# Streams' attention in a hybrid encoder step: 288 keys of a stream side by side, in three chunks of 96

## The chip, the core and the metric

The kernel runs on one core of a Trainium2 chip. The metric is the device time of one execution in microseconds, the median of several runs. A core has five engines that run side by side and wait for each other through semaphores: TensorE (matrix products; PE in the profile, its weight loads PEld), VectorE (DVE), ScalarE (ACT), GpSimd (POOL) and SyncE (SP), which here only issues transfers. Sixteen DMA engines move the data.

## The reference

One step of a single-layer encoder, for a prompt of 512 frames (with 16 meta tokens ahead) and for 8 running streams of 16 new frames each. All are projected together into eight parts: h, bg, cg (a gated convolution), q, k, v (attention with 8 heads) and gc, ga (gates). The attention is a difference of two maps. The streams' part, which alone is changed here, is for each head and stream:

```python
k_all = concatenate([cache_k, sk])      # 16 meta rows + 256 past frames + 16 new frames = 288 keys
v_all = concatenate([cache_v, sv])
s = einsum('bqhmd,bkhmd->bhmqk', q, k) * 64 ** -0.5     # two maps m, 64 wide each
p = softmax(s)
a = p[:, :, 0] - lam * p[:, :, 1]
o = einsum('bhqk,bkhd->bqhd', a, v)     # then an RMS norm for each head
```

No key of a stream is masked, as all lie in the past or in the queries' own chunk. Afterwards come the gated merge, a layer norm, a mixture of 32 experts and a second layer norm. The new keys and values are outputs too.

## The kernel before

`project_and_attend` projects and attends; `route` and `run_experts` follow it. The projection goes head by head: for head i there are eight units u = 0 to 7 (h, cg, bg, gc, ga, k, v, q), each a product of all 656 tokens (or the 640 without meta) with 128 weight columns. Every fp32 weight tile is split into a high part (ScalarE, `split`, L554) and a low part (VectorE, `split`, L783), and a unit is 2 halves x 8 k-tiles x 3 products (L349 to L351). The attention of head i - 1 is laid among the units of head i by `body` of TensorE, at L505: scores of the streams behind unit 0, transposes of their probabilities and the first prompt scores behind unit 1, values behind unit 2, the merge behind unit 3, and so on. The heads 2 to 7 run in a hardware loop. In the last turn of the loop (`units` false) there is no projection; the products with the first branch's weights (`branch_product`) stand in place of the units.

The 272 cached keys of the 8 streams are loaded for one head as 17 tiles of 128 rows: two full tiles for each stream (the first 256 keys), and one tile that holds the last 16 cached keys of all 8 streams. `turn_cache` transposes them (L396), and ScalarE (`take_cache`, L617) and VectorE (L866) copy them to `kcT`. The new 16 keys of all streams, another 128, stand in `kT`, as the projection leaves them.

So the scores of one group g of four streams (`sample_scores`, L399) have 512 columns: columns 0 to 255 by four products that each use 32 columns of the array and 32 rows of the result, one for each stream (the form `128*32` in the profile, called tiled in this text), then 128 columns against the last cached keys of all streams and 128 against the new keys of all streams, by two products of the full form `128*128`. In these 256 columns 7 of 8 keys are another stream's; VectorE's `maximum` (L871) adds a mask of -1e30 to them before it takes the maximum, and ScalarE's `exponent` (L626) takes the exponential of 512 columns. `sample_turn` (L414) transposes the probabilities as four tiles of 128 for each of the two groups (L422), `take_probT` copies them on both engines, and `sample_values` (L425) multiplies: for each group eight tiled products (four streams, two tiles, L434), one full product with the last cached rows (L436) and one with the new rows (L437), which are in `v_rows`.

An fp32 product shows as two instructions in the profile, one for each pass.

SP's queue is in order (L243 to L268): in unit u it waits until the low part of an earlier unit's weights is split, loads the weights of unit u, and in unit 6 loads the cached keys and values of this head (L266, L267), for use in the next turn. ScalarE stores the new keys and values of a head to memory in units 6 and 7 (`take_rows`, L647, semaphore `kv_stored`, six transfers a head). VectorE's `lay_out_q` (L971) copies the streams' queries at the end of a head and raises `q_maps_ready`, for which the scores wait.

Of the kernel before, what the change touches and what calls it, by code (L numbers as in the profile page):

```python
# [27 lines left out]
OWN = 2  # L46
LAM_INIT = 0.2
# [15 lines left out]
C_ID, C_SPREAD, C_MASK, C_UPPER = 0, 128, 384, 640  # L63
C_GROUP, C_EXPERT, C_BLOCK, C_FIRST, C_SIGN, C_TOKEN, C_COLUMN = 768, 800, 832, 848, 880, 881, 892
# [3 lines left out]
def constants():  # L68

    c = np.zeros((P, C_END), np.float32)  # L70
    row = np.arange(P)
    c[:, C_ID:C_ID + P] = np.eye(P)
    for g in range(2):

        for r in range(P):
            s, q = 4 * g + r // 32, r % 16
            c[r, C_SPREAD + P * g + 16 * s + q] = 1.0
            c[r, C_MASK + P * g:C_MASK + P * (g + 1)] = np.where(row // 16 == s, 0.0, MASKED)
# [26 lines left out]
def project_and_attend(nc, d, keep):  # L105

    with ExitStack() as ctx:
# [9 lines left out]
        hi_place, lo_place = slab(nc, ctx, "hi_slab", 3 * 17 * P), slab(nc, ctx, "lo_slab", 3 * 9 * P + 2 * T + TOK)  # L117
        ya_hi, ya_lo = hi_place("ya_hi", [P, KT, TOK], F32R, 0), lo_place("ya_lo", [P, KT, TOK], F32R, 0)
        k_cache, v_cache = hi_place("k_cache", [P, 17, P], F32, 0), hi_place("v_cache", [P, 17, P], F32, 17 * P)
        kcT = hi_place("kcT", [P, 17 * P], F32, 34 * P)  # L120
        probT = lo_place("probT", [P, 2, 4 * P], F32, 0)
# [21 lines left out]
        x_rows = [buf[:, 8 * n:8 * n + 8, :].rearrange("p a b -> p (a b)") for buf in (k_cache, v_cache) for n in range(2)]  # L143
        x_rows.append(kcT[:, 0:D])
        meta_rows = kcT[0:META, D:2 * D]
# [16 lines left out]
                 "k_cache_in", "v_cache_in", "t_full", "t_free", "o_full", "o_free", "r_full", "r_free",  # L162
# [49 lines left out]

        @block.sync
        def _(sp):
# [27 lines left out]

            def body(i, units, attend):  # L243
                if not units:
                    for m in range(KT):
                        load_branch(0, m, m % 2)
                    return
                for u, name in enumerate(UNITS):
                    n = NU * i + u
                    src = w_view[:, :, bass.ds(sp.snap(i * P + COL[name]) if not isinstance(i, int) else i * P + COL[name], P)]  # L250

                    wait(sp, s["split_lo"], n - 1)
                    if attend or u > 0:
                        sp.dma_start(w_raw[:, u % 2], src).then_inc(w_in_sem[u % 2], 16)
                    if u == 6:
                        for name, buf, done in (("cache_k", k_cache, "k_cache_in"), ("cache_v", v_cache, "v_cache_in")):
                            srcs = [d[name][0, :, P * t:P * (t + 1), bass.ds(sp.snap(i + 0) if not isinstance(i, int) else i, 1), :]
                                    .rearrange("s p h d -> p s (h d)") for t in range(OWN)]
                            srcs.append(d[name][0, :, OWN * P:CACHED, bass.ds(sp.snap(i + 0) if not isinstance(i, int) else i, 1), :])

                            if isinstance(i, int) and i == 0:
                                sp.wait_ge(s["turned"], TB)
                            else:
                                sp.wait_ge(s["o_full"], fill_o(i, O_ROWS) + 1)
                            for t in range(OWN):
                                sp.dma_start(buf[:, t:OWN * STREAMS:OWN, :], srcs[t]).then_inc(s[done], 16)  # L266
                            sp.dma_start(buf[:, 16, :], srcs[OWN]).then_inc(s[done], 16)  # L267

# [18 lines left out]
        def _(pe):  # L287
# [111 lines left out]
            def sample_scores(i):  # L399

                pe.wait_ge(s["q_maps_ready"], i)
                pe.wait_ge(s["t_free"], fill_t(i, 3))
                pe.wait_ge(s["o_free"], fill_o(i, 2) + 1)

                for g in range(2):
                    for j in range(4):

                        pe.matmul(bank_s[g][32 * j:32 * (j + 1), 0:2 * P], q_maps[:, 4 * g + j, :],
                                  kcT[:, 2 * P * (4 * g + j):2 * P * (4 * g + j + 1)], start=True, stop=True)
                    q_all = q_maps[:, 4 * g:4 * g + 4, :].rearrange("p s c -> p (s c)")  # L410
# [136 lines left out]
        def _(act):  # L547
# [65 lines left out]
            def take_cache_last(i, f):  # L613
                act.wait_ge(s["o_full"], fill_o(i, f // 2) + 1)
                act.copy(kcT[:, 4 * P * f:4 * P * (f + 1)], bank_o[:]).then_inc(s["o_free"], 1)

            def take_cache(i, f):  # L617
                act.wait_ge(s["t_full"], fill_t(i, f // 2) + 1)
                w = P * min(4, 17 - 4 * f)
# [84 lines left out]
            def body(i, units, attend):  # L704
                for u in range(NU):
# [19 lines left out]
                    if attend:  # L725
                        if u == 0:
# [6 lines left out]
                            exponent(i, 0, 4 * P)  # L733
# [45 lines left out]
        def _(v):  # L779
# [80 lines left out]
            def take_cache_last(i):  # L860
                for f in range(0, 5, 2):
                    v.wait_ge(s["t_full"], fill_t(i, f // 2) + 1)
                    w = P * min(4, 17 - 4 * f)
                    v.tensor_copy(kcT[:, 4 * P * f:4 * P * f + w], bank_t[:, 0:w]).then_inc(s["t_free"], 1)

            def take_cache(i):  # L866
                for f in (1, 3):
                    v.wait_ge(s["o_full"], fill_o(i, f // 2) + 1)
                    v.tensor_copy(kcT[:, 4 * P * f:4 * P * (f + 1)], bank_o[:]).then_inc(s["o_free"], 1)
# [23 lines left out]
            def take_probT(i):  # L893
                v.wait_ge(s["t_full"], fill_t(i, T_SAMPLE) + 1)
                v.tensor_copy(probT[:, 0, :], bank_t[:]).then_inc(s["t_free"], 1)
# [75 lines left out]
            def lay_out_q(i):  # L971
                for half in range(2):
                    v.wait_ge(evicted[half], NU * i + 8)
                for m in range(2):
                    r = slice(64 * m, 64 * m + 64)
                    q = qT[r, SEQ:TOK].rearrange("p (s q) -> p s q", q=NEW)
                    last = v.tensor_copy(q_maps[r, :, NEW * m:NEW * (m + 1)], q)
                last.then_inc(s["q_maps_ready"], 1)

            def body(i, units, attend):  # L980
                for u in range(NU):
# [18 lines left out]
                    if attend:  # L1000
                        if u == 0:
# [4 lines left out]
                            maximum(i, 0, 4 * P)  # L1006
# [958 lines left out]
```

## Time and profile before

| | before |
|---|---|
| median of 3 runs | 1183.04 us (1181.91 to 1183.41) |
| span of the profiled execution, first to last instruction | 1179.0 us |
| TensorE busy | 1151.9 us (98%) |
| VectorE busy | 738.6 us (63%) |
| ScalarE busy | 597.0 us (51%) |
| mean transfer rate | 179 GB/s |

The profile is of one execution. Its span leaves out what lies ahead of the first and behind the last instruction, so it is a little shorter than the times of the runs. Products on TensorE are pipelined, and the end of each is modelled: two that follow each other overlap in the rows, and the distance from one start to the next is the better measure of what one costs. Where rows are merged, `x8` counts the instructions and the second number runs from the first start to the last end. A bracket at a row's end is the idle time of the engine ahead of it and what ended that.

### The profile page before, as it was taken

To read this page: it belongs to the slowest core of one execution; us is meant where nothing else is said; L and a number is where in the kernel's file an instruction comes from. 1 tells how busy PE (TensorE), PEld (TensorE's weight loads), DVE (VectorE), ACT (ScalarE), POOL (GpSimd) and SP (SyncE) were. 2 spreads that over 40 slices of the span, in tenths; PEclk is the share of its full clock that TensorE was granted. 3 is DMA by queue.
4 is the path that set the end of the run, shared out by engine and by line. 5 is a ranking of instruction groups with operands and counts; after the bars stand their busy time and mean duration, and the time that the engine had idled before them with its cause. 6 is when DMAs were issued, how large, how long until landed. Compare 5 with 4: busy or idle time off the path is not lost. (4 is left out here: it accounts for less than half of the span.)

```text
span 1179.0 us, 20110 instructions
## 1 busy us (share of the span) xinstructions
PE 1151.9 (98%) x7145; PEld 1021.2 (87%) x7145; DVE 738.6 (63%) x1353; ACT 597.0 (51%) x1007; POOL 87.3 (7%) x91
## 2 busy tenths in 40 slices
PE   8999999999999999999999999899999999999997
PEld 8999999999999999899988999787788888888863
DVE  3326355365454653646555865656999999889945
ACT  3233343433434334343465733313688888888952
POOL 0000000000000000000000000011222222222113
PEclk9999999999999999999999999999999999999999
DMA  6623425325252152432623335722799999999916
GB/s 203 170 78 106 113 64 153 94 58 147 76 151 76 53 151 79 137 94 59 168 73 88 102 103 186 257 90 104 276 372 353 361 357 375 374 368 376 372 60 267
DMA packets 178484, 210.64 MB, mean 179 GB/s; under 512 B 14054, under 2 KB 141543, under 8 KB 178428
## 3 DMA queue, kind: packets, MB, share of 16 engines
q1 hardware_dynamic: 155440, 188.07, 48.2%
q10 hardware_dynamic: 13644, 10.77, 2.9%
q0 software_dynamic: 9344, 11.03, 2.7%
q8 instruction: 37, 0.61, 0.2%
q14 instruction: 19, 0.16, 0.0%
HBM read 200.19 MB, written 32.71 MB: 198 GB/s over the span
## 5 line engine op out<-in xcount | busy, mean ns | idle before, releaser
L349 PE MATMUL bank_u<-x_hi,w_hi 128*128 128x320 f32 (+1 forms) x1024 | 326.6, 319 | 0.4 <-DVE x_lo L788 0.4
L350 PE MATMUL bank_u<-x_lo,w_hi 128*128 128x320 f32 (+1 forms) x1024 | 318.9, 311 | 0.0
L351 PE MATMUL bank_u<-x_hi,w_lo 128*128 128x320 f32 (+1 forms) x1024 | 318.0, 311 | 0.0
L349 PEld LDWEIGHTS bank_u<-x_hi,w_hi 128*128 128x128 f32 x1024 | 192.5, 188 | 8.6 <-issue 7.1
L350 PEld LDWEIGHTS bank_u<-x_lo,w_hi 128*128 128x128 f32 x1024 | 192.9, 188 | 0.0
L351 PEld LDWEIGHTS bank_u<-x_hi,w_lo 128*128 128x128 f32 x1024 | 192.7, 188 | 0.0
L783 DVE TENSOR_TENSOR w_lo<-w_raw,w_hi 128x1024 fp32r<-128x1024 f32 x80 | 97.8, 1222 | 114.7 <-ACT w_hi L554 114.0
L554 ACT CAST w_hi<-w_raw 128x1024 fp32r<-128x1024 f32 x80 | 83.5, 1043 | 42.0 <-issue 28.3
L1550 PE MATMUL banks<-w_hi_space,xT_hi 128*128 128x512 f32 x256 | 102.5, 400 | 0.0
L1552 PE MATMUL banks<-w_hi_space,xT_lo 128*128 128x512 f32 x256 | 99.9, 390 | 0.0
L1551 PE MATMUL banks<-w_lo_space,xT_hi 128*128 128x512 f32 x256 | 99.8, 390 | 0.0
L633 ACT ACTIVATE prob<-bank_s,neg_max 128x512 f32<-128x512 f32 (+4 forms) x80 | 45.7, 572 | 88.0 <-DVE neg_max L884 87.9
L1672 DVE TENSOR_TENSOR w_lo_space<-second_up,w_hi_space 128x1024 fp32r<-128x1024 f32 x64 | 75.5, 1220 | 6.8 <-ACT w_hi_space L1619 6.6
L1672 DVE TENSOR_TENSOR w_lo_space<-first_up,w_hi_space 128x1024 fp32r<-128x1024 f32 x61 | 71.9, 1220 | 8.0 <-ACT w_hi_space L1619 8.0
L1619 ACT CAST w_hi_space<-second_up 128x1024 fp32r<-128x1024 f32 x64 | 64.1, 1048 | 12.9 <-DMA second_up<-in_w_gate_up 9.2
L1272 POOL TENSOR_SCALAR of_block<-const_sb,picks,choice_id 128x32 f32<-128x32 f32 x16 | 7.6, 488 | 796.2 <-DVE picks L1346 796.2
L1619 ACT CAST w_hi_space<-first_up 128x1024 fp32r<-128x1024 f32 x60 | 60.0, 1050 | 12.9 <-DMA first_up<-in_w_gate_up 12.9
L1552 PEld LDWEIGHTS banks<-w_hi_space,xT_lo 128*128 128x128 f32 x256 | 48.1, 188 | 10.3
L1551 PEld LDWEIGHTS banks<-w_lo_space,xT_hi 128*128 128x128 f32 x256 | 48.2, 188 | 9.1
L1550 PEld LDWEIGHTS banks<-w_hi_space,xT_hi 128*128 128x128 f32 x256 | 48.1, 188 | 9.0
L1571 PE MATMUL banks<-w_hi_space,aT_hi 128*128 128x512 f32 x128 | 49.9, 390 | 1.6 <-DVE aT_lo L1696 1.6
L1573 PE MATMUL banks<-w_hi_space,aT_lo 128*128 128x512 f32 x128 | 50.1, 391 | 0.0
(294 smaller groups left out, 2164.4 us busy)
## 6 DMA issues: line engine op xcount, KB each, us to landing
w_raw<-in_w_in SPq DMA_DIRECT2D x64, 512.0 KB, 4.2
first_up<-in_w_gate_up SPq DMA_DIRECT2D x16, 2048.0 KB, 12.4
second_up<-in_w_gate_up SPq DMA_DIRECT2D x16, 2048.0 KB, 12.4
first_down<-in_w_down SPq DMA_DIRECT2D x16, 1024.0 KB, 11.8
second_down<-in_w_down SPq DMA_DIRECT2D x16, 1024.0 KB, 11.5
k_cache<-in_cache_k SPq DMA_DIRECT2D x16, 512.0 KB
v_cache<-in_cache_v SPq DMA_DIRECT2D x16, 512.0 KB
w_raw<-in_w_branch SPq DMA_DIRECT2D x16, 512.0 KB, 4.4
```

The lines of the kernel that those rows point to most:

```text
L349: pe.matmul(out, w_hi[:, u % 2, k, :], x_hi[:, k, cols], start=(k == 0), stop=False)
L350: pe.matmul(out, w_hi[:, u % 2, k, :], x_lo[:, k, cols], start=False, stop=False)
L351: last = pe.matmul(out, w_lo[:, u % 2, k, :], x_hi[:, k, cols], start=False, stop=(k == KT - 1))
L554: act.copy(w_hi[:, u % 2], w_raw[:, u % 2]).then_inc(s["split_hi"], 1)
L783: v.tensor_tensor(w_lo[:, u % 2], w_raw[:, u % 2], w_hi[:, u % 2].bitcast(F32), ALU.subtract).then_inc(s["split_lo"], 1)
L1550: pe.matmul(bank_g[par][:], xT_hi[:, par, k, :], up_hi[:, k, :], start=(k == 0), stop=False)
L1551: pe.matmul(bank_g[par][:], xT_hi[:, par, k, :], up_lo[:, k, :], start=False, stop=False)
L1552: last = pe.matmul(bank_g[par][:], xT_lo[:, par, k, :], up_hi[:, k, :], start=False, stop=(k == KT - 1))
L1571: pe.matmul(bank_d[:, cols], aT_hi[:, k, :], down_hi[:, par, k, cols], start=(k == 0), stop=False)
L1573: last = pe.matmul(bank_d[:, cols], aT_lo[:, k, :], down_hi[:, par, k, cols], start=False, stop=(k == 1))
L1619: act.copy(up_hi[:, 2 * x:2 * x + 2, :], up_raw[par][:, 2 * x:2 * x + 2, :]).then_inc(up_hi_done, 1)
L1672: v.tensor_tensor(up_lo[:, s, :], up_raw[par][:, s, :], up_hi[:, s, :].bitcast(F32), ALU.subtract).then_inc(up_lo_done, 1)
```

## The change

A stream's 288 keys stand together in `kcT`, as [stream, key]: the cached ones are copied to their stream's place (`cache_group`), and VectorE's `lay_out_q` copies the 16 new ones there. The scores are then four tiled products of 288 columns for each group, with no full products and no mask. The probabilities are transposed as three chunks of 96 columns, and the cached values are loaded as three chunks of 96 rows for each stream, the last of 80. The 16 rows that are missing there are the new values; SP reads them back from the output in memory, once the stores of the head have landed (`load_new_values`, ahead of the weights of unit 3, or in the last turn ahead of the third branch weights). The values are 12 tiled products over 96 partitions for each group. The table of constants loses the mask's 256 columns. The core of the diff:

```diff
+KEYS = CACHED + NEW
+VC = 3
+VK = KEYS // VC
+V_LAST = CACHED - (VC - 1) * VK
...
-        k_cache, v_cache = hi_place("k_cache", [P, 17, P], F32, 0), hi_place("v_cache", [P, 17, P], F32, 17 * P)
-        kcT = hi_place("kcT", [P, 17 * P], F32, 34 * P)
-        probT = lo_place("probT", [P, 2, 4 * P], F32, 0)
+        k_cache, v_cache = hi_place("k_cache", [P, 17, P], F32, 0), hi_place("v_cache", [P, VC, STREAMS, P], F32, 17 * P)
+        kcT = hi_place("kcT", [P, STREAMS, KEYS], F32, 17 * P + VC * STREAMS * P)
+        probT = lo_place("probT", [P, 2, VC * P], F32, 0)
...
+        def cache_group(f):
+
+            if f < 4:
+                return kcT[:, 2 * f:2 * f + 2, 0:OWN * P], bank_t[:].rearrange("p (s c) -> p s c", s=2)
+            return kcT[:, :, OWN * P:CACHED], bank_t[:, 0:P].rearrange("p (s c) -> p s c", s=STREAMS)
...
+            def load_new_values(i):
+
+                head = i - 1 if isinstance(i, int) else sp.snap(i - 1)
+                sp.wait_ge(s["kv_stored"], 96 * i)
+                sp.dma_start(v_cache[V_LAST:VK, VC - 1, :, :],
+                             d["new_v_sample"][0, :, :, bass.ds(head, 1), :].rearrange("s q h d -> q s (h d)")).then_inc(s["v_new_in"], 16)
+
             def body(i, units, attend):
                 if not units:
                     for m in range(KT):
+                        if m == 2:
+                            load_new_values(i)
                         load_branch(0, m, m % 2)
...
+                    if attend and u == 3:
+                        load_new_values(i)
                     wait(sp, s["split_lo"], n - 1)
                     if attend or u > 0:
                         sp.dma_start(w_raw[:, u % 2], src).then_inc(w_in_sem[u % 2], 16)
...
-                        for name, buf, done in (("cache_k", k_cache, "k_cache_in"), ("cache_v", v_cache, "v_cache_in")):
-                            srcs = [d[name][0, :, P * t:P * (t + 1), bass.ds(sp.snap(i + 0) if not isinstance(i, int) else i, 1), :]
-                                    .rearrange("s p h d -> p s (h d)") for t in range(OWN)]
-                            srcs.append(d[name][0, :, OWN * P:CACHED, bass.ds(sp.snap(i + 0) if not isinstance(i, int) else i, 1), :])
-
-                            if isinstance(i, int) and i == 0:
-                                sp.wait_ge(s["turned"], TB)
-                            else:
-                                sp.wait_ge(s["o_full"], fill_o(i, O_ROWS) + 1)
-                            for t in range(OWN):
-                                sp.dma_start(buf[:, t:OWN * STREAMS:OWN, :], srcs[t]).then_inc(s[done], 16)
-                            sp.dma_start(buf[:, 16, :], srcs[OWN]).then_inc(s[done], 16)
+                        part = lambda name, lo, hi: d[name][0, :, lo:hi, bass.ds(sp.snap(i + 0) if not isinstance(i, int) else i, 1), :]
+                        if isinstance(i, int) and i == 0:
+                            sp.wait_ge(s["turned"], TB)
+                        else:
+                            sp.wait_ge(s["o_full"], fill_o(i, O_ROWS) + 1)
+                        for t in range(OWN):
+                            src = part("cache_k", P * t, P * (t + 1)).rearrange("s p h d -> p s (h d)")
+                            sp.dma_start(k_cache[:, t:OWN * STREAMS:OWN, :], src).then_inc(s["k_cache_in"], 16)
+                        sp.dma_start(k_cache[:, 16, :], part("cache_k", OWN * P, CACHED)).then_inc(s["k_cache_in"], 16)
+                        for c in range(VC):
+                            rows = VK if c < VC - 1 else V_LAST
+                            src = part("cache_v", VK * c, VK * c + rows).rearrange("s p h d -> p s (h d)")
+                            sp.dma_start(v_cache[0:rows, c, :, :], src).then_inc(s["v_cache_in"], 16)
...
-                        pe.matmul(bank_s[g][32 * j:32 * (j + 1), 0:2 * P], q_maps[:, 4 * g + j, :],
-                                  kcT[:, 2 * P * (4 * g + j):2 * P * (4 * g + j + 1)], start=True, stop=True)
-                    q_all = q_maps[:, 4 * g:4 * g + 4, :].rearrange("p s c -> p (s c)")
-                    pe.matmul(bank_s[g][:, 2 * P:3 * P], q_all, kcT[:, 16 * P:17 * P], start=True, stop=True)
-                    pe.matmul(bank_s[g][:, 3 * P:4 * P], q_all, kT[:, META + SEQ:T], start=True, stop=True).then_inc(scores[g], 1)
+                        last = pe.matmul(bank_s[g][32 * j:32 * (j + 1), 0:KEYS], q_maps[:, 4 * g + j, :], kcT[:, 4 * g + j, :], start=True, stop=True)
+                    last.then_inc(scores[g], 1)
...
-                    for t in range(4):
-                        last = pe.transpose(bank[:, P * t:P * (t + 1)], prob[:, g, P * t:P * (t + 1)], ident)
+                    for c in range(VC):
+                        last = pe.transpose(bank[0:VK, P * c:P * (c + 1)], prob[:, g, VK * c:VK * (c + 1)], ident)
...
+                pe.wait_ge(s["v_new_in"], 16 * i)
                 pe.wait_ge(s["t_free"], fill_t(i, T_SAMPLE) + 1)
                 pe.wait_ge(s["o_free"], fill_o(i, O_ROWS) + 1)
                 for g in range(2):
                     cols = slice(P * g, P * (g + 1))
-                    for t in range(OWN):
+                    for c in range(VC):
                         for j in range(4):
-                            pe.matmul(bank_o[32 * j:32 * (j + 1), cols], probT[:, g, P * t + 32 * j:P * t + 32 * (j + 1)],
-                                      v_cache[:, OWN * (4 * g + j) + t, :], start=(t == 0), stop=False)
-                    pe.matmul(bank_o[:, cols], probT[:, g, 2 * P:3 * P], v_cache[:, 16, :], start=False, stop=False)
-                    last = pe.matmul(bank_o[:, cols], probT[:, g, 3 * P:4 * P], v_rows[:, 4, :], start=False, stop=True)
+                            last = pe.matmul(bank_o[32 * j:32 * (j + 1), cols], probT[0:VK, g, P * c + 32 * j:P * c + 32 * (j + 1)],
+                                             v_cache[0:VK, c, 4 * g + j, :], start=(c == 0), stop=(c == VC - 1))
...
-                act.copy(kcT[:, 4 * P * f:4 * P * f + w], bank_t[:, 0:w]).then_inc(s["t_free"], 1)
+                act.copy(*cache_group(f)).then_inc(s["t_free"], 1)
...
-                act.copy(probT[:, 1, :], bank_o[:]).then_inc(s["o_free"], 1)
+                act.copy(probT[0:VK, 1, :], bank_o[0:VK, 0:VC * P]).then_inc(s["o_free"], 1)
...
-                    if n == 0:
-                        v.tensor_tensor(bank_s[m][:, 2 * P:4 * P].rearrange("p (x c) -> p x c", x=2),
-                                        bank_s[m][:, 2 * P:4 * P].rearrange("p (x c) -> p x c", x=2),
-                                        const[:, C_MASK + P * m:C_MASK + P * (m + 1)].rearrange("p (x c) -> p x c", x=1).to_broadcast((P, 2, P)), ALU.add)
-                    else:
+                    if n > 0:
 
                         v.memset(bank_s[m][0:CHUNK, w - CHUNK:w], MASKED)
-                    v.drain()
+                        v.drain()
                     v.tensor_reduce(neg_max[:, m:m + 1], bank_s[m][:, 0:w], AX.X, ALU.max)
...
-                    last = v.tensor_copy(q_maps[r, :, NEW * m:NEW * (m + 1)], q)
+                    v.tensor_copy(q_maps[r, :, NEW * m:NEW * (m + 1)], q)
+                last = v.tensor_copy(kcT[:, :, CACHED:KEYS], kT[:, META + SEQ:T].rearrange("p (s q) -> p s q", q=NEW))
                 last.then_inc(s["q_maps_ready"], 1)
```

## Rows read from the trace of the kernel before

**Rows 1.** Busy time by stretch: PE, PEld, DVE, ACT, POOL, granted clock, DMA share, GB/s.
```profile
226.00:302.00 76.00, 75.84 (x540) 69.84 (x538) 39.41 (x90) 29.96 (x68) 0.00 (x0) 1.00 0.37 102
830.00:1120.00 290.00, 286.73 (x1398) 241.14 (x1397) 267.94 (x304) 249.06 (x336) 62.98 (x60) 1.00 0.96 358
```
**Rows 2.** Timeline of TensorE, scores of one head: start, us from first to last, instructions merged.
```profile
158.77 0.64 PE L408 MATMUL bank_s<-kcT,q_maps 128*32 128x256 f32 x8
159.34 0.49 PE L411 MATMUL bank_s<-kcT,q_maps 128*128 128x128 f32 x2
...
159.98 0.64 PE L408 MATMUL bank_s<-kcT,q_maps 128*32 128x256 f32 x8
...
161.25 0.31 PE L350 MATMUL bank_u<-x_lo,w_hi 128*128 128x328 f32 x1
161.40 0.31 PE L351 MATMUL bank_u<-x_hi,w_lo 128*128 128x328 f32 x1
```
**Rows 3.** Timeline of TensorE: transposes of probabilities, and narrow transposes elsewhere.
```profile
168.32 0.60 PE L422 MATMUL bank_t<-const_sb,prob 128*128 128x128 f32 x4
...
604.02 1.04 PE L502 MATMUL bank_u<-const_sb,u_last 128*18 128x128 f32 x8
```
**Rows 4.** Timeline of TensorE, values of the same head and what follows them.
```profile
176.98 0.64 PE L434 MATMUL bank_o<-v_cache,probT 128*32 128x128 f32 x16
...
178.19 0.64 PE L434 MATMUL bank_o<-v_cache,probT 128*32 128x128 f32 x16
178.77 0.49 PE L436 MATMUL bank_o<-v_cache,probT 128*128 128x128 f32 x2
...
179.32 0.27 PE L463 MATMUL bank_t<-const_sb,mix 128*128 128x128 f32 x1
179.43 0.27 PE L464 MATMUL bank_t<-const_sb,mix 128*32 128x128 f32 x1
...
180.29 0.42 PE L349 MATMUL bank_u<-x_hi,w_hi 128*128 128x320 f32 x1
```
**Rows 5.** Timeline of TensorE: a full product over 96 partitions.
```profile
213.12 0.40 PE L471 MATMUL bank_o<-mixT_meta,v_meta 96*128 96x512 f32 x1
213.36 1.02 PE L473 MATMUL bank_o<-w_out_raw,v_rows 128*128 128x512 f32 x2
```
**Rows 6.** Timeline of TensorE's weight loads at the second group of values.
```profile
178.19 0.38 PEld L434 LDWEIGHTS bank_o<-v_cache,probT 128*32 128x32 f32 x16
```
**Rows 7.** Last store of a head, its landing time (view of DMAs), the next weight load.
```profile
151.98 0.53 ACTq L664 DMA_DIRECT2D out_new_v_sample<-v_rows  x1
...
out_new_v_sample<-v_rows ACTq DMA_DIRECT2D x8, 64.0 KB, 2.2
...
155.25 0.37 SPq L254 DMA_DIRECT2D w_raw<-in_w_in  x1
```
**Rows 8.** Timeline of VectorE in unit 2: mixed map, eviction of bg.
```profile
176.59 0.37 DVE L929 SCALAR_TENSOR_TENSOR mix<-prob,inv,mix 128x144 f32<-128x144 f32 x1
...
178.01 0.88 DVE L857 TENSOR_TENSOR yc<-bank_u,conv 128x320 f32 x2
```
**Rows 9.** Timelines of VectorE and TensorE at the scores of the last head.
```profile
617.14 0.43 DVE L875 TENSOR_TENSOR bank_s<-bank_s,const_sb 128x256 f32<-128x256 f32 x1
617.64 0.69 DVE L882 TENSOR_REDUCE neg_max<-bank_s 128x1 f32<-128x512 f32 x1
...
619.86 0.89 DVE L955 TENSOR_TENSOR yc<-bank_u,gate 128x320 f32<-128x320 f32 x2
...
620.49 0.39 PE L365 MATMUL bank_u<-x_hi,w_hi 128*128 128x320 f32 x1 [0.97 <-DVE yc L955]
```
**Rows 10.** Groups by line and shape: count, busy us, mean ns, idle before.
```profile
L882 DVE TENSOR_REDUCE neg_max<-bank_s 128x1 f32<-128x272 f32 x16 | 7.1, 442 | 1.2
...
L562 ACT CAST x_hi<-bank_t 128x128 fp32r<-128x128 f32 x1 | 0.3, 271 | 0.0
...
L620 ACT COPY kcT<-bank_t 128x128 f32<-128x128 f32 x7 | 1.9, 267 | 15.5 <-PE bank_t L396 15.5
```

More of the change, by code:

```diff
@@ L60 @@
 NU = len(UNITS)
-C_ID, C_SPREAD, C_MASK, C_UPPER = 0, 128, 384, 640
-C_GROUP, C_EXPERT, C_BLOCK, C_FIRST, C_SIGN, C_TOKEN, C_COLUMN = 768, 800, 832, 848, 880, 881, 892
+C_ID, C_SPREAD, C_UPPER = 0, 128, 384
+C_GROUP, C_EXPERT, C_BLOCK, C_FIRST, C_SIGN, C_TOKEN, C_COLUMN = 512, 544, 576, 592, 624, 625, 636
 C_END = C_COLUMN + P
@@ L77, in constants @@
             c[r, C_SPREAD + P * g + 16 * s + q] = 1.0
-            c[r, C_MASK + P * g:C_MASK + P * (g + 1)] = np.where(row // 16 == s, 0.0, MASKED)
     c[:, C_UPPER:C_UPPER + P] = row[:, None] < row[None, :]
@@ L115, in project_and_attend @@
         w_hi, w_lo = sb("w_hi", [P, 2, KT, P], F32R), sb("w_lo", [P, 2, KT, P], F32R)
-        hi_place, lo_place = slab(nc, ctx, "hi_slab", 3 * 17 * P), slab(nc, ctx, "lo_slab", 3 * 9 * P + 2 * T + TOK)
+        hi_place, lo_place = slab(nc, ctx, "hi_slab", 17 * P + VC * STREAMS * P + STREAMS * KEYS), slab(nc, ctx, "lo_slab", 3 * 9 * P + 2 * T + TOK)
         ya_hi, ya_lo = hi_place("ya_hi", [P, KT, TOK], F32R, 0), lo_place("ya_lo", [P, KT, TOK], F32R, 0)
-        k_cache, v_cache = hi_place("k_cache", [P, 17, P], F32, 0), hi_place("v_cache", [P, 17, P], F32, 17 * P)
-        kcT = hi_place("kcT", [P, 17 * P], F32, 34 * P)
-        probT = lo_place("probT", [P, 2, 4 * P], F32, 0)
+        k_cache, v_cache = hi_place("k_cache", [P, 17, P], F32, 0), hi_place("v_cache", [P, VC, STREAMS, P], F32, 17 * P)
+        kcT = hi_place("kcT", [P, STREAMS, KEYS], F32, 17 * P + VC * STREAMS * P)
+        probT = lo_place("probT", [P, 2, VC * P], F32, 0)
         at = 3 * 9 * P
@@ L141, in project_and_attend @@
         lam_in, lam_tmp = sb("lam_in", [P, 256]), sb("lam_tmp", [P, 64])
-        x_rows = [buf[:, 8 * n:8 * n + 8, :].rearrange("p a b -> p (a b)") for buf in (k_cache, v_cache) for n in range(2)]
-        x_rows.append(kcT[:, 0:D])
-        meta_rows = kcT[0:META, D:2 * D]
+        flat = [k_cache[:].rearrange("p a b -> p (a b)"), v_cache[:].rearrange("p c s d -> p (c s d)"), kcT[:].rearrange("p s k -> p (s k)")]
+        x_rows = [buf[:, D * n:D * (n + 1)] for buf in flat[0:2] for n in range(2)]
+        x_rows.append(flat[2][:, 0:D])
+        meta_rows = flat[2][0:META, D:2 * D]
         state_rows = mixT[0:20, 0:2, :].rearrange("p a b -> p (a b)")
@@ L161, in project_and_attend @@
                  "turned", "turned_hi", "turned_lo", "meta_turned", "meta_hi", "meta_lo", "state_turned", "hist_done", "split_hi", "split_lo", "half_done", "hist_ready",
-                 "k_cache_in", "v_cache_in", "t_full", "t_free", "o_full", "o_free", "r_full", "r_free",
+                 "k_cache_in", "v_cache_in", "v_new_in", "t_full", "t_free", "o_full", "o_free", "r_full", "r_free",
                  "max_ready0", "max_ready1", "exp_done0", "exp_done1", "scores0", "scores1", "mix_ready",
@@ L614, in take_cache_last @@
                 act.wait_ge(s["o_full"], fill_o(i, f // 2) + 1)
-                act.copy(kcT[:, 4 * P * f:4 * P * (f + 1)], bank_o[:]).then_inc(s["o_free"], 1)
+                act.copy(kcT[:, 2 * f:2 * f + 2, 0:OWN * P], bank_o[:].rearrange("p (s c) -> p s c", s=2)).then_inc(s["o_free"], 1)
             def take_cache(i, f):
                 act.wait_ge(s["t_full"], fill_t(i, f // 2) + 1)
-                w = P * min(4, 17 - 4 * f)
-                act.copy(kcT[:, 4 * P * f:4 * P * f + w], bank_t[:, 0:w]).then_inc(s["t_free"], 1)
+                act.copy(*cache_group(f)).then_inc(s["t_free"], 1)
             def take_probT(i):
                 act.wait_ge(s["o_full"], fill_o(i, O_TURN) + 1)
-                act.copy(probT[:, 1, :], bank_o[:]).then_inc(s["o_free"], 1)
+                act.copy(probT[0:VK, 1, :], bank_o[0:VK, 0:VC * P]).then_inc(s["o_free"], 1)
             def exponent(i, n, w):
@@ L732, in body @@
                                 send_last()
-                            exponent(i, 0, 4 * P)
+                            exponent(i, 0, KEYS)
                         if 1 <= u <= 4:
@@ L862, in take_cache_last @@
                     v.wait_ge(s["t_full"], fill_t(i, f // 2) + 1)
-                    w = P * min(4, 17 - 4 * f)
-                    v.tensor_copy(kcT[:, 4 * P * f:4 * P * f + w], bank_t[:, 0:w]).then_inc(s["t_free"], 1)
+                    v.tensor_copy(*cache_group(f)).then_inc(s["t_free"], 1)
             def take_cache(i):
@@ L868, in take_cache @@
                     v.wait_ge(s["o_full"], fill_o(i, f // 2) + 1)
-                    v.tensor_copy(kcT[:, 4 * P * f:4 * P * (f + 1)], bank_o[:]).then_inc(s["o_free"], 1)
+                    v.tensor_copy(kcT[:, 2 * f:2 * f + 2, 0:OWN * P], bank_o[:].rearrange("p (s c) -> p s c", s=2)).then_inc(s["o_free"], 1)
             def maximum(i, n, w):
@@ L894, in take_probT @@
                 v.wait_ge(s["t_full"], fill_t(i, T_SAMPLE) + 1)
-                v.tensor_copy(probT[:, 0, :], bank_t[:]).then_inc(s["t_free"], 1)
+                v.tensor_copy(probT[0:VK, 0, :], bank_t[0:VK, 0:VC * P]).then_inc(s["t_free"], 1)
             def take_rows(i):
@@ L1005, in body @@
                                 split_conv()
-                            maximum(i, 0, 4 * P)
+                            maximum(i, 0, KEYS)
                             if not units:
```

## The prediction

> **What bounds the kernel now.** I read first the busy time by stretches of the span [rows 1]. The stretch 226 to 302 us is about one head: TensorE is busy for 75.84 of 76.00 us at a granted clock of 1.00, while VectorE works 39.41 us, ScalarE 29.96 us and the DMA engines 0.37 of the time. So in the projection and attention stage TensorE's own stream is the bound, and what the change is worth there is what it takes out of that stream. The later stretch 830 to 1120 us is another matter: there the DMA engines are at 0.96. Next I read the stream itself in order of time, at the three places that the change touches: scores [rows 2], transposes of the probabilities [rows 3] and values [rows 4]. A busy sum is useless here, since one fp32 product appears as two instructions and consecutive ones overlap; I go by the distance from one start to the next. Last I looked for what else the touched instructions wait for [rows 7 to 10].
>
> **The unit prices.** A transpose with 128 moving columns costs 0.11 us: four take 0.60 from the first start to the last end, one alone 0.27, so (0.60 - 0.27) / 3 [rows 3, 4]. Sixteen tiled value instructions (four streams, two key tiles, two passes) take 178.77 - 178.19 = 0.58 us up to the start of the next full product [rows 4]. If the four streams run beside each other that is four passes of 0.109 and 0.14 for leaving the tiled form; one after another they would need 16 x 0.109 = 1.74. So four abreast it is. The tiled scores say the same: two passes of 256 columns at 0.214 and 0.14 make the 0.57 between 158.77 and 159.34 [rows 2]. The full pair behind the tiled ones, 128 columns in two passes, should cost 0.22; from 159.34 to 159.98 two pairs take 0.64 [rows 2], which leaves 0.10 on the first full product after the tiled ones and 0.10 on the way back to them. So each change of form costs 0.1 to 0.2 us, and the old kernel makes several in each block because it mixes tiled and full products.
>
> **Scores, once a head.** Now the block runs from 158.77 to the second ordinary product at 161.25: 2.48 us [rows 2]. Afterwards it is two groups of two passes of 288 columns: 4 x 0.214 x 288/256 = 0.96; then 0.14 to leave the form, 0.10 on the first full product and 0.15 for that product, the distance of ordinary products (161.25 to 161.40). Sum 1.35, a gain of 1.13 in each of the seven heads whose scores stand among projections: 7.9 us.
>
> **Values, once a head.** Now from 176.98 to the second transpose at 179.43: 2.45 us [rows 4]. Afterwards 2 groups x 3 chunks x 2 passes = 12 passes of four abreast, 12 x 0.109 = 1.31, then 0.14, then the first transpose at 0.11 + 0.10: 1.66. The gain is 0.79, over eight heads 6.3 us. What no row shows is a tiled product over 96 partitions. The nearest are a tiled one over 128 [rows 4] and a full one over 96 [rows 5]; the latter gives way to the next product after 0.24 us for 512 columns, no extra for a changed form and no gain for fewer partitions. I take the price of 128 partitions; as bounds, four abreast at 0.109 and, far off, all four in sequence (a rival below).
>
> **Transposes of the probabilities, once a head.** Eight become six. Each still moves 128 columns of the identity, so 2 x 0.11 = 0.22 goes. They now have 96 stationary columns; a run of eight with 18 columns kept the same distance, (1.04 - 0.27) / 7 = 0.11 [rows 3]. Over eight heads 1.75 us.
>
> **Scores of the last head.** These stand before the first gated product, which goes k by k behind VectorE's splitting of the conv output; I take the splitting's times as unchanged, so little is won there. But the next product waits 0.97 us until 620.49 for VectorE's eviction, which begins at 619.86 [rows 9] because VectorE first does the two maxima: twice mask 0.43 and reduction 0.69 [rows 9]. The masks go, and a reduction over 288 instead of 512 costs about 0.45 (272 took 0.442 [rows 10]). VectorE gets to the eviction 2 x (0.43 + 0.24) = 1.3 us or more earlier. TensorE itself is done at 620.49 - 0.97 = 619.52, its first half three products of 0.15 sooner, near 619.1; an eviction of half of 0.89 behind that ends near 619.6. So the restart moves from 620.49 to some 619.6: I take 0.85 of the wait.
>
> **What is added, and what hides it.** (1) The copy of the new keys into the streams' place, 128x128, on VectorE behind the copies of the queries: some 0.2 to 0.3 us on an engine with 36 us to spare in a head, and the products of a whole unit stand between it and the scores; nothing. (2) ScalarE's copy of the last 16 cached keys now writes with a stride. It is tight: TensorE starts the scores right behind it. A read-out of that shape into eight separate places took 0.271 us, the present contiguous one 0.267 [rows 10]; nothing, with 0.1 x 7 = 0.7 us as upper bound and zero as lower. (3) The read-back. SP now waits for all stores of the previous head before it issues the read-back and then the weights of unit 3, and these weights and all later loads queue behind that wait; unit 3's split on ScalarE waits for them. The last store, of the new value rows, is issued at 151.98 and takes 2.2 us to land, 154.2; the weight load behind went out at 155.25 anyway [rows 7]. So SP's wait ends a microsecond before the old one does, and the 64 KB, a like-sized store took 2.2, are there some 20 us before the values at 176.98 [rows 4]. The issue itself is one more of 0.37 us on SP [rows 7]. Nothing; without that cover each microsecond of SP's delay beyond the time until unit 3's split would be TensorE's. (4) The cached values come as 96, 96 and 80 partitions, same bytes, wanted in the next head; nothing. (5) The smaller softmax and copies relieve VectorE and ScalarE, which bound nothing in a head; nothing, except in the last head as above.
>
> **What is late next.** With values and transposes 1.0 us shorter, TensorE meets VectorE's chain in unit 2 sooner. The mixed map is done at 176.59 + 0.37 = 176.96 and its transpose comes at 179.32; the eviction that unit 3 needs is done by 178.01 + 0.88 = 178.89 and unit 3 starts at 180.29, 0.86 behind the second transpose [rows 4, 8]. After the change the transpose comes at about 178.3 and unit 3 at 179.3. The margins fall from 2.4 to 1.3 and from 1.4 to 0.4, still positive, so no new wait.
>
> **The sum.** 7.9 + 6.3 + 1.75 + 0.85 = 16.8 us. The profiled span is 1179.0; the median of the three runs is 1183.04, 4.0 more, which lies outside the span and stays. Span 1162.2, time 1166.2 us.
>
> **Rivals.** (a) Slower: tiled products over 96 partitions don't run four abreast, at the values' twelve passes. For it: no row has that form. Against: the full product over 96 partitions behaves as one over 128 [rows 5]. Price: 48 instead of 12 passes, 36 x 0.109 = 3.9 us a head, 31.4 in all, so 1166.2 + 31.4 = 1197.6. It decides once a pass of four takes 0.109 + 16.8/8/12 = 0.28 us. 
> (b) Weight loads in the way: tiled products that share all rows wait for the loads of their group. Were it so, each group of four loads, 0.38 / 4 = 0.095 us [rows 6], would stand before its pass: 16 passes x 0.095 x 8 = 12.2 us, time 1178.4. Against it: the sixteen loads span 178.19 to 178.57 while the products run, and four passes with loads in front would take 0.82 instead of 0.58 [rows 4, 6]. The Trainium skill says so in TensorE: Matmul & The Clock Gate, Part 3: loads overlap running products only where the row groups differ. By that rule the change is worth less; this trace disagrees for the 128-partition form.
> (c) Unit 2 gives its lead back to VectorE's chain, since the margin of 0.4 us is thin: then the 0.79 + 0.22 of eight heads go, 8.1 us, time 1174.3; a part of it is likelier than all.
> (d) The expert stage, bound by DMA [rows 1], swallows the lead: 1183. Against it: its loads are issued behind buffers that TensorE's and VectorE's work frees, so the whole stage moves.
>
> **How the numbers follow.** Forecast 0.80, (a) 0.05, (b) 0.02, (c) 0.08, (d) 0.03; 0.02 for more than the sum. The price of the changes of form bounds the gain: if 0.14 + 0.10 in both blocks of a head vanished, 8 x 0.48 = 3.8 us more, 1162.4. Upwards I go half way into (c) and add the 0.7 of the strided copy: 1172. A change below 0.2% can't be told from none here. Faster: 0.80 + 0.02 + 0.08 + 0.02 = 0.92; the same 0.03; slower 0.05.
>
> **What would show it.** Right: each head is 1.13 + 0.79 + 0.22 = 2.1 us shorter; score products at 288 columns in four starts of about 0.24; 48 tiled value instructions in some 1.45 us up to the next transpose; no idle entry on TensorE before unit 3 or at the values. Wrong: starts of the 96-row products spread 0.1 apart (a), idle time before unit 3 put down to VectorE (c), an expert stage that begins earlier and ends no earlier (d), or weight loads for unit 3 issued late by SP.

## The result and the profile after

The changed kernel takes 1165.72 us (median of 4 runs, 1164.53 to 1166.13) where the kernel before, now with four runs, took 1182.47: a ratio of 0.9859, with a 95% interval of 0.9847 to 0.9870. That is 16.75 us less; 16.8 less were forecast, to 1166.2 us.

The gain sits where the sum put it. One row for each of two heads shows the period, the time from one head to the next: the first transposes of the cached keys, before and after (timelines of TensorE: start, us from first to last, instructions merged).

```profile
226.63 0.66 PE L396 MATMUL bank_t<-const_sb,k_cache 128*128 128x128 f32 x4 [0.16 <-ACT v_rows L653]
...
302.45 0.66 PE L396 MATMUL bank_t<-const_sb,k_cache 128*128 128x128 f32 x4 [0.16 <-ACT v_rows L653]
```

```profile
223.35 0.65 PE L400 MATMUL bank_t<-const_sb,k_cache 128*128 128x128 f32 x4 [0.16 <-ACT v_rows L651]
...
297.00 0.66 PE L400 MATMUL bank_t<-const_sb,k_cache 128*128 128x128 f32 x4 [0.16 <-ACT v_rows L651]
```

75.82 us became 73.65, 2.17 less, and 1.13 + 0.79 + 0.22 = 2.14 were forecast. The three blocks themselves, in the same view of the changed kernel, answer to [rows 2 to 4]:

```profile
157.65 1.18 PE L411 MATMUL bank_s<-kcT,q_maps 128*32 128x288 f32 x16
158.76 0.42 PE L353 MATMUL bank_u<-x_hi,w_hi 128*128 128x328 f32 x1
159.01 0.31 PE L354 MATMUL bank_u<-x_lo,w_hi 128*128 128x328 f32 x1
...
166.09 0.49 PE L422 MATMUL bank_t<-const_sb,prob 128*96 128x128 f32 x3
166.41 0.49 PE L422 MATMUL bank_o<-const_sb,prob 128*96 128x128 f32 x3
...
174.52 1.52 PE L435 MATMUL bank_o<-v_cache,probT 96*32 96x128 f32 x48
175.97 0.33 PE L462 MATMUL bank_t<-const_sb,mix 128*128 128x128 f32 x1
176.13 0.27 PE L463 MATMUL bank_t<-const_sb,mix 128*32 128x128 f32 x1
...
177.00 0.42 PE L353 MATMUL bank_u<-x_hi,w_hi 128*128 128x320 f32 x1
```

The scores take 159.01 - 157.65 = 1.36 us (2.48 before, 1.35 forecast). The values take 176.13 - 174.52 = 1.61 (2.45 before, 1.66 forecast). The three transposes stand 0.11 apart, (0.49 - 0.27) / 2. None of these rows but those of the period carries a bracket, so TensorE waits at none of the three blocks nor ahead of unit 3. The 48 weight loads of the values (timeline of the loads) lie beside their products, from 174.52 to 175.77; twelve groups of them ahead of their passes, at the 0.095 us of [rows 6], would have added 1.1 us to the block.

```profile
174.52 1.25 PEld L435 LDWEIGHTS bank_o<-v_cache,probT 96*32 96x32 f32 x48 [0.20 <-issue]
```

What was said to be hidden is hidden. Here are the rows that answer to [rows 7] and [rows 8]: ScalarE's last store, its landing time, SP's read-back and the next weight load; then VectorE's mixed map and eviction.

```profile
150.86 0.53 ACTq L662 DMA_DIRECT2D out_new_v_sample<-v_rows  x1
...
out_new_v_sample<-v_rows ACTq DMA_DIRECT2D x8, 64.0 KB, 2.1
...
153.20 0.33 SPq L239 DMA_DIRECT2D v_cache<-out_new_v_sample  x1
154.13 0.37 SPq L257 DMA_DIRECT2D w_raw<-in_w_in  x1
...
174.22 0.37 DVE L922 SCALAR_TENSOR_TENSOR mix<-prob,inv,mix 128x144 f32<-128x144 f32 x1
...
175.64 0.88 DVE L855 TENSOR_TENSOR yc<-bank_u,conv 128x320 f32 x2
```

SP's wait ends at 153.20, and the weights behind it go out at 154.13, 0.93 us later, when their own wait ends. In unit 2 the map is done at 174.59 for a transpose at 175.97, and the eviction at 176.52 for a unit that starts at 177.00: margins of 1.4 and 0.5 us, where 1.3 and 0.4 were foretold. The two added copies are as cheap as was said: VectorE's copy of the new keys takes 0.227 us, ScalarE's strided copy of the last cached keys 0.266, where the contiguous one took 0.267.

The expert stage remains as it was in [rows 1]: the same 290 us, measured from a point 17 us earlier, show 0.96 for the DMA engines. Behind the projection at most 0.4 us of the lead is lost (the span against the projection, worked out below).

```profile
813.00:1103.00 290.00, 286.00 (x1395) 240.48 (x1394) 267.66 (x308) 248.42 (x337) 63.16 (x60) 1.00 0.96 357
```

### The profile page after: what moved, and what is told of

Same layout as the page of the kernel before. It is cut to its first block and busy times, and to the rows that moved or that the text cites. A ratio compares the mean times of both kernels' runs of the same rounds, so it can differ in the third digit from the quotient of the medians.

```text
span 1163.6 us, 20100 instructions
## 1 busy us (share of the span) xinstructions
PE 1134.7 (98%) x7129; PEld 1008.7 (87%) x7129; DVE 728.2 (63%) x1345; ACT 591.9 (51%) x1007; POOL 87.4 (8%) x91
## 5 line engine op out<-in xcount | busy, mean ns | idle before, releaser
L631 ACT ACTIVATE prob<-bank_s,neg_max 128x288 f32<-128x288 f32 (+4 forms) x80 | 42.6, 533 | 78.6 <-DVE neg_max L877 78.5
L1507 POOL DMA_INDIRECT y_choice<-y_rows,choice x32 | 32.8, 1024 | 230.9 <-ACT y_rows L1631 230.9
```

Of the source, the lines that this page charges most:

```text
L631: act.activation(prob[:, m, 0:w], bank_s[m][:, 0:w], ACT.Exp, bias=neg_max[:, m:m + 1], scale=SCALE, accum_out=row_sum[:, m:m + 1]).then_i ...
```

## The experiments

Every ratio is against runs of the kernel before in the same set, whose medians lay between 1179.8 and 1180.8 us. So different sets are compared by these ratios, in which the changed kernel has 0.9859, and by the periods.

**Changes of form alone.** The kernel before, with its products in another order.

```diff
@@ sample_scores
                         pe.matmul(bank_s[g][32 * j:32 * (j + 1), 0:2 * P], ...
+                for g in range(2):
                     q_all = q_maps[:, 4 * g:4 * g + 4, :].rearrange("p s c -> p (s c)")
@@ sample_values
-                                      v_cache[:, OWN * (4 * g + j) + t, :], start=(t == 0), stop=False)
+                                      v_cache[:, OWN * (4 * g + j) + t, :], start=(t == 0 and g == 0), stop=False)
+                for g in range(2):
+                    cols = slice(P * g, P * (g + 1))
                     pe.matmul(bank_o[:, cols], probT[:, g, 2 * P:3 * P], v_cache[:, 16, :], ...
-                    last = pe.matmul(... v_rows[:, 4, :], start=False, stop=True)
+                    last = pe.matmul(... v_rows[:, 4, :], start=False, stop=(g == 1))
```

> The kernel before, with the same products in another order: in the scores and in the values the tiled products of both groups first, then the full ones of both. Two changes of form fewer in each block. Theory (each change of form costs: 0.14 to leave the tiled form, 0.10 on the first full product, 0.10 on the way back): 0.34 us less in each block, a head's period 75.81 - 0.68 = 75.13 us, about 5 us of the 16.8 in all, time some 1177.5 us. Rival (only the count of streamed columns and passes matters): period 75.81 and the time of before.

It took 1176.64 us, 0.9964 of the kernel before (0.9951 to 0.9976), so about 4 us less where 5 were expected, within the interval; the period is 75.15 us. Its timeline of TensorE, scores and values:

```profile
158.46 1.07 PE L408 MATMUL bank_s<-kcT,q_maps 128*32 128x256 f32 x16
159.46 0.49 PE L412 MATMUL bank_s<-kcT,q_maps 128*128 128x128 f32 x2
...
160.61 0.32 PE L350 MATMUL bank_u<-x_lo,w_hi 128*128 128x328 f32 x1
...
176.34 1.08 PE L435 MATMUL bank_o<-v_cache,probT 128*32 128x128 f32 x32
177.35 0.49 PE L439 MATMUL bank_o<-v_cache,probT 128*128 128x128 f32 x2
...
178.45 0.27 PE L467 MATMUL bank_t<-const_sb,mix 128*32 128x128 f32 x1
```

The scores take 2.15 instead of 2.48 us, the values 2.11 instead of 2.45: 0.33 and 0.34 for two changes of form each, with not a product less. So the order alone gives 0.67 of the 2.17 us that the change takes out of a head; the other 1.50 are passes and columns. The Trainium skill, TensorEngine Tiling (Array Packing), section Key Properties, says that a change of the tiling mode drains TensorE. This run agrees in so far as a change costs time, and gives the price; that draining is the reason isn't shown.

**SP's wait, one and two loads earlier.** In the changed kernel, `if attend and u == 3` ahead of the read-back becomes:

```diff
-                    if attend and u == 3:
+                    if attend and u == 2:
                         load_new_values(i)
```

> The changed kernel, with SP's wait for the stores of the last head and the read-back one load earlier, ahead of the weights of unit 2 instead of unit 3. Theory (the wait ends at about 153.2 in the profile, and unit 2's weights, 4.2 us to land, are split at about 162): no TensorE wait, period 73.65 us as in the changed kernel. Rival (SP's wait is already near its limit): the period grows by some microseconds.

It took 1165.06 us (0.9864 of the kernel before, 0.9844 to 0.9884), and the period stays at 73.64. With `u == 1`:

> The same wait one load earlier still, ahead of the weights of unit 1. Theory: these are then issued at about 153.5 instead of some 15 us sooner and land near 158, but ScalarE wants to split them at about 151.7, ahead of its copies of the transposed keys; so TensorE waits about 6 us in each of seven heads, period near 79.5 us, time near 1206 us. Rival (other work covers it): nothing, or up to 1 us a head.

It took 1222.16 us, 1.0348 of the kernel before (1.0320 to 1.0375), with a period of 82.27 us from 240.22 to 322.49. The sign and the place are right, the size is not: 8.6 us a head instead of 5.9. Its timelines (SP, ScalarE, TensorE) and its busy time by stretch, in the head before this period, show why:

```profile
161.54 0.34 SPq L239 DMA_DIRECT2D v_cache<-out_new_v_sample  x1
162.08 1.00 SPq L257 DMA_DIRECT2D w_raw<-in_w_in  x2
...
166.55 1.04 ACT L553 CAST w_hi<-w_raw 128x1024 fp32r<-128x1024 f32 x1 [8.29 <-DMA w_raw<-in_w_in]
...
168.14 1.11 PE L400 MATMUL bank_t<-const_sb,k_cache 128*128 128x128 f32 x4 [5.84 <-ACT kcT L618]
168.90 0.62 PE L353 MATMUL bank_u<-x_hi,w_hi 128*128 128x328 f32 x1
169.32 0.47 PE L354 MATMUL bank_u<-x_lo,w_hi 128*128 128x328 f32 x1
169.59 0.47 PE L355 MATMUL bank_u<-x_hi,w_lo 128*128 128x328 f32 x1
...
173.83 0.27 PE L400 MATMUL bank_t<-const_sb,k_cache 128*128 128x128 f32 x1
...
168.00:172.00 4.00, 3.86 (x16) 3.82 (x17) 1.46 (x2) 1.01 (x3) 0.00 (x0) 0.50 0.37 110
```

The same transposes in the changed kernel (timeline of TensorE):

```profile
153.81 0.60 PE L400 MATMUL bank_t<-const_sb,k_cache 128*128 128x128 f32 x4
...
156.95 0.27 PE L400 MATMUL bank_t<-const_sb,k_cache 128*128 128x128 f32 x1
```

The weights of unit 1 go out at 162.08, ScalarE waits for them 8.29 us, and its copy of the first keys, for which TensorE waits, hangs behind that: 5.84 us idle, just the chain foretold. But behind this idle time the granted clock is 0.50, that is 1.2 instead of 2.4 GHz, and ordinary products come 0.27 us apart instead of 0.15. From these transposes to the last one of the cached keys 5.69 us go by (173.83 - 168.14) instead of 3.14 (156.95 - 153.81), 2.55 more. With the 5.84 that makes 8.4 of the 8.5 us by which this head is longer (82.19, from 158.03 to 240.22). So the wait costs nothing ahead of unit 2's weights, and ahead of unit 1's more than the whole change brings.

**VectorE's relief taken back.** In the changed kernel:

```diff
+                    if n == 0:
+                        v.tensor_tensor(bank_s[m][:, 288:512], bank_s[m][:, 0:224], const[:, 0:224], ALU.min)
+                        v.drain()
-                    v.tensor_reduce(neg_max[:, m:m + 1], bank_s[m][:, 0:w], AX.X, ALU.max)
+                    v.tensor_reduce(neg_max[:, m:m + 1], bank_s[m][:, 0:512 if n == 0 else w], AX.X, ALU.max)
```

> The changed kernel, with VectorE's old work in the streams' softmax put back at nearly the old cost: an added operation over 224 columns on scratch columns (minimum with constants of 0 and 1, so the maximum isn't changed) and the reduction over 512 columns instead of 288. Theory (VectorE's relief is worth nothing in the heads, and only the last head's restart gains by it): period 73.65 us, and the restart after the first gated product of the last head 0.6 us later, 0.6 us in all. Rival (the relief is part of the gain in every head): the period grows by some tenths, several microseconds in all.

It took 1166.08 us (0.9873, 0.9852 to 0.9894) with a period of 73.64. In the last head the restart comes 8.19 us behind the start of the first gated product (605.06 - 596.87), 7.60 in the changed kernel (605.71 - 598.11): 0.59 later. So VectorE's smaller softmax is worth 0.6 us in all; ScalarE's shorter exponential was left in. The two restarts, with VectorE's eviction ahead of each, the changed kernel first:

```profile
598.11 0.39 PE L369 MATMUL bank_u<-x_hi,w_hi 128*128 128x320 f32 x1 [1.25 <-DVE x_lo L934]
...
605.08 0.89 DVE L948 TENSOR_TENSOR yc<-bank_u,gate 128x320 f32<-128x320 f32 x2 [0.77 <-PE bank_u L371]
...
605.71 0.39 PE L369 MATMUL bank_u<-x_hi,w_hi 128*128 128x320 f32 x1 [0.30 <-DVE yc L948]
```

```profile
604.42 0.89 DVE L951 TENSOR_TENSOR yc<-bank_u,gate 128x320 f32<-128x320 f32 x2
...
605.06 0.39 PE L369 MATMUL bank_u<-x_hi,w_hi 128*128 128x320 f32 x1 [0.90 <-DVE yc L951]
```

**Values one unit later.** If changes of form cost, the values should stand straight ahead of the prompt scores, which change the form anyway.

```diff
-                        if u == 2:
-                            sample_values(i)
-                        if u == 3:
+                        if u == 4:
                             sample_merge(i)
                         if 2 <= u <= 5:
                             prompt_turn(i, u - 2)
+                        if u == 3:
+                            sample_values(i)
...
```

The copies of their results on ScalarE and VectorE move along, which the cut leaves out.

> The changed kernel, with the streams' values one unit later, behind the second transposes of the prompt and straight ahead of the third prompt scores (which are tiled by rows), and the merge one unit later too. The products are the same; the tiled values no longer return to the full form before the prompt scores change the form anyway. Theory (changes of form cost time): one change fewer in each head, 0.14 to leave and about 0.06 to 0.10 on the first full product, some 0.2 us a head, period 73.45 us, 1.6 us in all, about 1164.0 us. Rival (the values' place has no price): 73.65 us; or, if a wait comes of the shorter way to the merge, more.

It took 1169.09 us (0.9905, 0.9888 to 0.9921), with a period of 74.32, 0.67 longer, which is 4.7 us in seven heads: a miss. Timelines of VectorE and TensorE in units 2 and 3, then who waited for whom (us in total, times, longest):

```profile
174.17 0.30 PE L462 MATMUL bank_t<-const_sb,mix 128*128 128x128 f32 x1 [0.23 <-DVE mix L922]
...
174.98 0.88 DVE L855 TENSOR_TENSOR yc<-bank_u,conv 128x320 f32 x2
...
175.61 0.39 PE L353 MATMUL bank_u<-x_hi,w_hi 128*128 128x320 f32 x1 [0.38 <-DVE yc L855]
...
183.15 1.52 PE L435 MATMUL bank_o<-v_cache,probT 96*32 96x128 f32 x48
184.60 0.94 PE L452 MATMUL bank_s<-kT,qT 64*128 64x400 f32 x4
```

```profile
PE bank_u L353 <- DVE yc L855: 2.6, 7, 0.4
...
PE bank_t L462 <- DVE mix L922: 1.4, 6, 0.3
...
PEld bank_u L353 <- DVE w_lo L781: 5.3, 7, 0.8
```

In unit 3 the prompt scores now follow the tiled values directly, but unit 2 has lost the 1.5 us of values that gave VectorE time for its mixed map, its weight split and its eviction. TensorE, its weight loads included, now waits for all three, last for the eviction. The margins of 1.4 and 0.5 us that the changed kernel has left there are less than what was taken out. That is rival (c), brought about. Unit 3 starts here at 175.61, while the two evictions of unit 2 end at 175.86: it waits for the first of them only. So the margin of the changed kernel is nearer 0.9 us (the first ends near 175.64 + 0.44 = 176.1, the unit starts at 177.00; an estimate, as the row merges the two) than 0.5. What the saved change of form is worth here isn't shown apart from the waits.

**The last head.** The scores' 1.1 us brought nothing there: the first gated product starts 2.43 us behind the start of the scores, before and after (612.23 - 609.80; 598.11 - 595.68), now with 1.25 us of idle time in it, for the first conv split (timelines of TensorE, before and after; the row of 598.11 stands above).

```profile
609.80 0.64 PE L408 MATMUL bank_s<-kcT,q_maps 128*32 128x256 f32 x8 [0.76 <-ACT kcT L615]
...
612.23 0.39 PE L365 MATMUL bank_u<-x_hi,w_hi 128*128 128x320 f32 x1
```

```profile
595.68 1.18 PE L411 MATMUL bank_s<-kcT,q_maps 128*32 128x288 f32 x16 [0.76 <-ACT kcT L614]
```

First the split of the next weights was moved behind the sixth conv split, on ScalarE and VectorE:

```diff
                 for k in range(KT):
+                    if k == 6:
+                        split(HEADS, 1)
                     act.copy(x_hi[:, k, 0:TOK], yc[:, k])...
...
```

VectorE's part is the same, and the split in the old place goes; both are left out of the cut.

> The changed kernel, with the split of the second branch weight tile of the last turn behind the sixth of the eight splits of the conv output instead of ahead of all (on ScalarE and VectorE). Theory (in the last head the shorter scores gained nothing since the first gated product waits for the first conv split, 1.25 us): the product starts about 1.0 us earlier and some 0.5 us of this is left at its end, since the later conv splits then come closer to its pace. Rival (that wait isn't what bounds the last head): the next product starts where it did, no gain.

It took 1164.49 us (0.9866, 0.9850 to 0.9883). The theory fell: 2.43 us again, since ScalarE now waits 0.75 us in the place of that split, for TensorE's transposes. And the product became 0.31 us longer. The expectation for this move and the values a unit later together:

> Both of these together. Theory: their gains add, 1.6 + 0.5 = some 2 us below the changed kernel, about 1163.6 us.

They gave 1169.67 us (0.9907, 0.9891 to 0.9924), with a period of 74.33: no gain to add, since neither had one.

Next, with the split still moved, the two copies of the last conv rows were put into that wait:

```diff
-                                take_cache_last(i, 3)
                                 store_last()
+                                take_cache_last(i, 3)
                                 split_conv()
```

> The changed kernel with the weight split of the last turn behind the sixth conv split, as before, and besides ScalarE's two copies of the last conv rows (1.05 us) ahead of its second copy of transposed keys instead of behind it. Theory (in the last head ScalarE waits 0.75 us for TensorE's transposes ahead of that copy, and the conv splits hang behind copy and rows; so only work put into that wait moves them): the scores start some 0.2 us later, the first gated product starts 2.43 - 0.9 = about 1.5 us after the scores' start instead of 2.43, some 0.7 us earlier in all. Rival (the product's start hangs on something else, as its fixed distance of 2.43 us from the scores suggests): 2.4 us again.

```profile
593.73 0.58 ACT L614 COPY kcT<-bank_o 128x512 f32<-128x512 f32 x1 [0.75 <-PE bank_o L400]
```

```profile
593.50 1.05 ACT L677 COPY w_out_raw<-bank_u 18x512 f32<-18x512 f32 x2
594.45 0.58 ACT L614 COPY kcT<-bank_o 128x512 f32<-128x512 f32 x1
...
595.17 1.18 PE L411 MATMUL bank_s<-kcT,q_maps 128*32 128x288 f32 x16 [0.75 <-ACT kcT L614]
596.65 0.39 PE L369 MATMUL bank_u<-x_hi,w_hi 128*128 128x320 f32 x1 [0.30 <-DVE x_lo L939]
```

The first fence is the run with the split alone, the second the one with the rows ahead (timelines of ScalarE and TensorE). The product now starts 596.65 - 595.17 = 1.48 us behind the scores. From the first transposes of the last head to the restart after the product, 13.41 us go by instead of 14.04 (604.58 - 591.17; 605.71 - 591.67): 0.6 us gained. The time was 1163.21 us, 0.9859 of the kernel before (0.9817 to 0.9902); in the time of a whole execution that can't be told from the changed kernel.

## Why the prediction was right, point by point

- **The bound.** TensorE's stream sets the heads, and all that was taken out of it came back as time: 2.17 us in each period against 2.14. From the first transposes of keys to the last products of the projection, the seven periods, the last head's restart (0.66) and the transposes and values behind it (1.06) make 15.2 + 0.66 + 1.06 = 16.9 us.
- **Scores, values, transposes.** 1.12, 0.84 and 0.22 us against 1.13, 0.79 and 0.22. The 0.05 on the values is the first transpose behind the tiled products: 0.16 from 175.97 to 176.13, not the 0.21 taken from the full fp32 pair.
- **The changes of form.** Shown by the order alone, 0.33 and 0.34 us for a pair.
- **96 partitions, rivals (a) and (b).** The open form was four abreast: twelve passes of 0.109 and 0.14 make 1.45, and 174.52 to 175.97 is 1.45. So neither serial products nor waiting weight loads. The Trainium skill's sentence that loads overlap running products only where the row groups differ (TensorE: Matmul & The Clock Gate, Part 3) doesn't hold for this form either: 48 loads and 48 products, which share their rows, stand in these 1.45 us. The prediction's argument against (b) compared 0.82 with 0.58, though the 0.58 hold 0.14 for leaving the form; like with like it is 0.96 against 0.58, so the argument was stronger than it said.
- **The read-back.** Its cover was as said, and the experiments show how far the wait can be moved ahead: to unit 2's load, not to unit 1's.
- **Rival (c)** didn't come. The margin was 0.5 us as the prediction counts it, and nearer 0.9 by the eviction that unit 3 really waits for; the run with the values a unit later shows what comes when it is used up.
- **The last head: a term mis-sized.** 0.85 us were taken for the restart, 0.66 came: from the first product to the restart 8.26 us before (620.49 - 612.23) and 7.60 after. The step that failed is the end of the eviction, "near 619.6": VectorE starts 0.1 us behind the product's half and TensorE 0.1 to 0.2 behind the eviction, and neither was in the estimate.
- **The sum against the span: a step that was wrong.** The 4.0 us between 1179.0 and the median were put outside the span. The changed kernel's profiled execution took 1165.39 with a span of 1163.6, so 1.8 lie outside. With the same 1.8, the profiled execution of the kernel before took about 1180.8, and the other two of the 4.0 are the difference between executions. The spans differ by 15.4 only. In the projection, from the first transposes of keys (75.11 and 76.18) to the last product with the second branch (739.73 and 723.89), the changed kernel is 16.9 us shorter, but its profiled execution began 1.1 us later and ended its later stages 0.4 slower. The eight experiments put the first point between 74.98 and 76.64 us in either kernel's layout (75.11 and 75.47 with the old one), so this is scatter of the start, not a price of the change. That median and forecast agree within 0.5 us is partly luck; that they agree within 1 to 2 us is not.
- **The range.** Half of (c) is 4.05, and with the 0.7 of the strided copy the upper end is 1166.2 + 4.05 + 0.7 = 1171.0, not 1172. Nothing hangs on it.

## What to carry to other kernels

Where a stream on TensorE is the bound, price it by the distances from start to start, and count changes of tiling form as work: here each pair of them cost a third of a microsecond, and 30% of what a head gained was to be had by order alone. Work in the stream is also the cover of other engines' chains: before more is taken from one place, compare what is taken with the margin of the next chain there. A wait in an in-order transfer queue can be free ahead of one load and dear ahead of the one before it, as here; work out from which load on.

## What was not expected of the hardware

- Behind 5.84 us without a product the granted clock stood at 0.50, and an ordinary product cost 0.27 instead of 0.15 us; that made this wait of 5.8 us cost 8.5.
- A product over 96 partitions in the tiled form, which no row of the kernel before showed, cost what one over 128 costs: four abreast, 0.109 us a pass.
- The first transpose behind tiled products cost 0.16 us, a full fp32 product in that place 0.21.
